# Edges of the SSD scan and plain seams: exponentials of three groups in one stretch, the output norm group by group, token sums and spreads some blocks later in TensorE's order

**Trace summary.** One profiled execution on the slowest core, in us unless ns is written; L12 is line 12 of the kernel. 1 busy time (PEld: TensorE's weight loads), 2 busy tenths in 40 slices (PEclk: granted clock), 3 DMA queues, 4 the chain that ended last, 5 costly groups with the idle time before them and its releaser, 6 DMA issues.

```text
span 2136.4 us, 29134 instructions
## 1 busy us (share of the span) xinstructions
PE 2080.3 (97%) x11436; PEld 1726.1 (81%) x11436; DVE 1296.8 (61%) x2286; ACT 871.3 (41%) x1561; POOL 142.3 (7%) x155
## 2 busy tenths in 40 slices
PE   8999999999999999998899999999999999999998
PEld 6877779888888978886789888888888898888887
DVE  5378757877755687637864877766566365333324
ACT  4267754534431354438733544431231243222221
POOL 0000002000000200004602000000110020000001
PEclk9999999999999999998999999999999999999999
DMA  8110002333356233334422332346322223332332
GB/s 274 62 40 21 21 21 79 108 99 91 95 186 214 86 95 102 94 108 151 135 74 75 98 100 90 98 130 224 132 87 91 87 80 94 94 96 92 89 91 67
DMA packets 69592, 217.56 MB, mean 102 GB/s; under 512 B 8016, under 2 KB 11344, under 8 KB 69200
## 3 DMA queue, kind: packets, MB, share of 16 engines
q1 hardware_dynamic: 67440, 209.34, 30.6%
q10 hardware_dynamic: 2016, 6.36, 1.0%
HBM read 212.32 MB, written 2.23 MB: 100 GB/s over the span
## 4 chain that ended last, share of the span: by engine, by line
PE 84%; DVE 9%; ACT 4%; issue 2%; POOL 1%; DMA 0%; SPq 0%; DVEq 0%; ACTq 0%
PE bank L804 25%; PE bank L808 25%; PE bank L806 25%; DVE pbuf L2089 1%; PE bank L1080 1%; PE bank L749 1%; PE bank L1057 1%; DVE wlo L1786 1%; DVE pbuf L2108 1%; POOL h L699 1%; DVE xlo L1800 1%; PE bank L985 1%; PE bank L1034 1%; DVE tmp L1811 1%; PE bank L796 1%
## 5 line engine op out<-in xcount | busy, mean ns | idle before, releaser
L804 PE MATMUL bank<-xhi,whi 128*128 128x512 f32 (+1 forms) x1848 | 708.2, 383 | 14.5 <-DVE xlo L1800 8.3
L808 PE MATMUL bank<-xhi,wlo 128*128 128x512 f32 (+1 forms) x1848 | 700.4, 379 | 0.0
L806 PE MATMUL bank<-xlo,whi 128*128 128x512 f32 (+1 forms) x1848 | 700.3, 379 | 0.0
L1330 ACT ACTIVATE whi<-raw 128x1024 fp32r<-128x1024 f32 (+1 forms) x321 | 333.3, 1040 | 731.2 <-PE bank L808 706.0
L1786 DVE TENSOR_TENSOR wlo<-raw,whi 128x1024 fp32r<-128x1024 f32 (+1 forms) x321 | 389.9, 1215 | 295.7 <-ACT whi L1330 295.4
L804 PEld LDWEIGHTS bank<-xhi,whi 128*128 128x128 f32 x1848 | 349.7, 189 | 88.5 <-issue 12.0
L808 PEld LDWEIGHTS bank<-xhi,wlo 128*128 128x128 f32 x1848 | 349.7, 189 | 69.8
L806 PEld LDWEIGHTS bank<-xlo,whi 128*128 128x128 f32 x1848 | 350.1, 189 | 67.6
L804 PE MATMUL bank<-hid_hi,whi 128*128 128x512 f32 (+1 forms) x624 | 226.3, 363 | 0.0
L808 PE MATMUL bank<-hid_hi,wlo 128*128 128x512 f32 (+1 forms) x624 | 224.4, 360 | 0.0
L806 PE MATMUL bank<-hid_lo,whi 128*128 128x512 f32 (+1 forms) x624 | 224.4, 360 | 0.0
(11 more groups left out here) (278 smaller groups left out, 2432.6 us busy)
## 6 DMA issues: line engine op xcount, KB each, us to landing
raw<-w SPq DMA_DIRECT2D x297, 512.0 KB, 3.6
ada_w<-w_ada SPq DMA_DIRECT2D x64, 384.0 KB, 4.0
raw<-w SPq DMA_DIRECT2D x24, 384.0 KB, 3.2
row<-cum_rows SPq DMA_DIRECT2D x32, 256.0 KB, 3.7
xbuf<-exp_rows SPq DMA_DIRECT2D x24, 256.0 KB, 3.5
w_k<-w_cmp ACTq DMA_DIRECT2D x1, 2048.0 KB, 10.1
w_v<-w_cmp ACTq DMA_DIRECT2D x1, 2048.0 KB, 9.6
out_t<-h SPq DMA_DIRECT2D x16, 128.0 KB, 1.7
```

The costliest lines, as they stand in the source:

```text
L804: pe.matmul(bk[:, tok], whi[w][:, cols], hi[:, k, tok], start=k == 0, stop=False, skip_group_check=split)
L806: pe.matmul(bk[:, tok], whi[w][:, cols], lo[:, k, tok], start=False, stop=False, skip_group_check=split)
L808: return pe.matmul(bk[:, tok], wlo[w][:, cols], hi[:, k, tok], start=False, stop=last, skip_group_check=split)
L1330: act.activation(whi[g % SLOTS][:, 0:n], raw[g % RAWS][:, 0:n], ACT.Copy).then_inc(s_hi, 1)
```

**Starting point.**

- time, median of 3: 2134.38 us (2130.38 to 2134.99)
- profiled execution, own time: 2138.12 us
- its span: 2136.4 us
- PE busy: 2080.3 us (97%)
- DVE busy: 1296.8 us (61%)
- ACT busy: 871.3 us (41%)
- POOL busy: 142.3 us (7%)
- chain that ended last: PE 84%, DVE 9%, ACT 4%, issue 2%, POOL 1%

**Computes.**

```python
def rms_norm(x, gain): ...            # x * rsqrt(mean(x*x) + 1e-6) * gain

def ssd_scan(x, dt, a, bm, cm):       # per chunk of 128 tokens, 32 heads, 4 groups of 8 heads
    ...
    def step(state, inp):
        x_k, dt_k, b_k, c_k = inp
        acs = jnp.cumsum(dt_k * a_g, axis=1)
        seg = acs[:, :, None] - acs[:, None, :]
        lmat = jnp.exp(jnp.where(causal, seg, -jnp.inf))
        cb = jnp.einsum("blgn,bsgn->blsg", c_k, b_k)
        w = cb[..., None] * lmat * dt_k[:, None]
        y = jnp.einsum("blsgh,bsghp->blghp", w, x_k)
        y = y + jnp.einsum("blgn,bghpn->blghp", c_k, state) * jnp.exp(acs)[..., None]
        decay = jnp.exp(acs[:, -1:] - acs) * dt_k
        state = (state * jnp.exp(acs[:, -1])[..., None, None]
                 + jnp.einsum("bsgn,bsgh,bsghp->bghpn", b_k, decay, x_k))
        return state, y
    ...

def ssd_mixer(h, w_in, ...):
    ...
    y = ssd_scan(x_ssm, dt, a, bm, cm) + d_skip.astype(f32)[:, None] * x_ssm
    y = y.reshape(b, s, SSD_D_INNER) * jax.nn.silu(z.astype(f32))
    yg = y.reshape(b, s, SSD_GROUPS, SSD_D_INNER // SSD_GROUPS)
    yg = yg * lax.rsqrt(jnp.mean(yg * yg, axis=-1, keepdims=True) + RMS_EPS)
    y = (yg.reshape(b, s, SSD_D_INNER) * norm_w.astype(f32)).astype(h.dtype)
    return y @ w_out

def first_block(x, ...):
    for i in range(2):
        m = (nsa_mixer, ssd_mixer)[i](rms_norm(h, gains[0]), ...)
        h = h + rms_norm(m, gains[1])
        f = conv_ffn(rms_norm(h, gains[2]), ...)
        h = h + rms_norm(f, gains[3])
```

**Patch.** In the scan ScalarE makes the exponentials of groups 0, 1 and 2 in one stretch, ahead of the last two gate tiles; the decay of the first chunk's inputs is done by GpSimd alone (8 heads instead of 4); of the two panels that were split just ahead of the scan one is split earlier and one at group 12. The output norm's roots, reciprocals and spreads go group by group, the first two within groups 14 and 15; the last group is gated after three operand blocks. SSD_OUT takes banks 7 and 3 first. In the plain seams TensorE makes the tail's sums and spread one block later, the whole norm's sums three blocks later and its spread three blocks later, and the low part of the fourth panel comes after the last operand instead of between them.

```diff
--- before.py
+++ after.py
...
 IN_RING = (0, 1, 6, 7, 2, 3)
-OUT_BANKS = {"CONV_OUT": (0, 1, 6, 7, 0, 1, 2, 3)}
+OUT_BANKS = {"CONV_OUT": (0, 1, 6, 7, 0, 1, 2, 3), "SSD_OUT": (7, 3, 0, 1, 0, 1, 2, 3)}
 HELD = 4
...
                         spread_row(U)
+                    if U == 10:
+                        sp.wait_ge(s_cv, 40)
                     if U >= 10:
...
                 if g == scan_at + 5:
-                    scan_rows(8, 12)
-                if g == scan_at + 6:
-                    scan_rows(12, 8 * NT + 2)
+                    scan_rows(8, 8 * NT + 2)
                 for half, name in enumerate(("DOWN1", "DOWN2")):
...
             def decay_x(G):
-                c, hs = G // 4, slice(8 * (G % 4) + 4, 8 * (G % 4) + 8)
+                c, hs = G // 4, slice(8 * (G % 4) + (4 if G >= 4 else 0), 8 * (G % 4) + 8)
                 pool.wait_ge(s_xd, G + 1)
                 pool.tensor_tensor(xdec[:, hs, :], xdt[:, hs, :],
-                                   acs[:, 1, c, hs].unsqueeze(2).to_broadcast([P, 4, HD]),
+                                   acs[:, 1, c, hs].unsqueeze(2).to_broadcast([P, 4 if c else 8, HD]),
                                    ALU.mult).then_inc(s_xdec, 1)
...
                     for kb in range(KD):
-                        if q is not None and t == first and kb == KD - 1:
+                        if q is not None and t == first + 1 and kb == 2:
                             sums_before(q)
-                        if q is not None and t == first + 1 and kb == KD // 2:
+                        if q is not None and t == first + 1 and kb == KD - 1:
                             spread(q, None)
...
             def tail_norm(q, name):
-                return [((2, 1), step(sums_after, q, TAIL)), ((2, 3), step(spread_after, q, TAIL, name))]
+                return [((2, 2), step(sums_after, q, TAIL)), ((2, 4), step(spread_after, q, TAIL, name))]
             project_in("UP1", Q_F1_PRE, out_banks_left("NSA_OUT"), in_head=tail_norm(Q_NSA_POST, "NSA_OUT"))
...
                 pe.wait_ge(s_xdec, G + 1)
-                pe.wait_ge(s_xda, G + 1)
+                if c:
+                    pe.wait_ge(s_xda, G - 4 + 1)
                 pe.wait_ge(s_bt, c + 1)
...
                 mm.then_inc(s_gb, 1)
+            def spread_ready(g):
+                pe.wait_ge(s_gn, g + 1)
+                spread_group(g)
             def scan_ahead():
...
                     group_sums(G - 2)
+                if G == 4 * NT - 1:
+                    pe.wait_ge(s_xd, 4 * NT)
+                    spread_ready(0)
                 outputs(G)
...
                     states(G)
+            pe.wait_ge(s_xd, 4 * NT)
+            spread_ready(1)
             group_sums(4 * NT - 2)
-            pe.wait_ge(s_gn, 1)
-            pe.wait_ge(s_xd, 4 * NT)
-            for g in range(3):
-                spread_group(g)
-            pe.wait_ge(s_yk, 4 * NT)
             def last_sums():
                 group_sums(4 * NT - 1)
-            def last_spread():
-                pe.wait_ge(s_gn, 2)
-                spread_group(3)
-            project_out("SSD_OUT", yhi, ylo, Q_SSD_POST, [[]] * 4, between=[(4, last_sums), (8, last_spread)])
+            scan_left = [[(s_stk, 4 * (NT - 1))], [(s_yk, 4 * NT - 1)], [], [], [], [], [(s_yk, 4 * NT)], []]
+            project_out("SSD_OUT", yhi, ylo, Q_SSD_POST, scan_left,
+                        between=[(3, step(spread_ready, 2)), (4, last_sums), (8, step(spread_ready, 3))])
             project_in("UP2", Q_F2_PRE, out_banks_left("SSD_OUT"), in_head=tail_norm(Q_SSD_POST, "SSD_OUT"))
...
                     act.activation(segs(U), segs(U), ACT.Exp, scale=-1.0).then_inc(s_ee, 1)
+            def keep_b(c):
+                act.wait_ge(s_xtp, 5 * c + 1)
+                if c >= 2:
+                    act.wait_ge(s_st, 4 * (c - 1))
+                act.activation(btoks[c % 2][:, :, :].rearrange("p g n -> p (g n)"), bank[1][:, :], ACT.Copy)\
+                    .then_inc(s_bt, 1)
             def first_exps():
                 segment_exps(0)
+                weight_hi(st + 39 + SLOTS)
                 act.activation(acs[:, 1:3, :, :], acs[:, 1:3, :, :], ACT.Exp).then_inc(s_dec, 1)
                 segment_exps(1)
+                keep_b(0)
+                segment_exps(2)
             weight_hi(st + SLOTS + 1)
...
             for c in range(1, 41):
-                if c > 2:
+                if 2 < c < 39:
                     weight_hi(st + c + SLOTS)
...
                 act.wait_ge(s_xd, G + 1)
-                if c:
-                    act.wait_ge(s_st, G - 4 + 1)
+                act.wait_ge(s_st, G - 4 + 1)
                 for hd in range(8 * g, 8 * g + 4):
                 ins.then_inc(s_xda, 1)
-            def keep_b(c):
-                act.wait_ge(s_xtp, 5 * c + 1)
-                if c >= 2:
-                    act.wait_ge(s_st, 4 * (c - 1))
-                act.activation(btoks[c % 2][:, :, :].rearrange("p g n -> p (g n)"), bank[1][:, :], ACT.Copy)\
-                    .then_inc(s_bt, 1)
             def group_square(G):
...
                                zb[:, 4 * g:4 * g + 4, c * P:(c + 1) * P], ACT.Square).then_inc(s_gq, 1)
-            keep_b(0)
-            decay_x(0)
+            def group_roots(g):
+                act.wait_ge(s_gs, 4 * (NT - 1) + g + 1)
+                act.activation(gst[:, 1, 4 * g:4 * g + 4], stat_ps[:, 4 * g:4 * g + 4], ACT.Sqrt,
+                               scale=1.0 / (4 * P), bias=eps).then_inc(s_gr, 1)
             for G in range(4 * NT):
                 c, g = G // 4, G % 4
-                if 2 <= G + 1 < 4 * NT:
+                if 3 <= G + 1 < 4 * NT:
                     segment_exps(G + 1)
-                if G + 1 < 4 * (NT - 1):
+                if 4 <= G + 1 < 4 * (NT - 1):
                     decay_x(G + 1)
+                if G == 4 * (NT - 1):
+                    weight_hi(st + 40 + SLOTS)
+                if G == 4 * NT - 2:
+                    act.activation(small[:, 13:14], small[:, 12:13], ACT.Sqrt)
+                    group_roots(0)
                 if g == 2 and c + 1 < NT - 1:
                     keep_b(c + 1)
+                if G == 4 * NT - 1:
+                    group_roots(1)
                 if G >= 1:
                     group_square(G - 1)
-            act.activation(small[:, 13:14], small[:, 12:13], ACT.Sqrt)
-            group_square(4 * NT - 1)
-            def group_roots(cols, sums):
-                act.wait_ge(s_gs, sums)
-                act.activation(gst[:, 1, cols], stat_ps[:, cols], ACT.Sqrt, scale=1.0 / (4 * P), bias=eps)\
-                    .then_inc(s_gr, 1)
-            group_roots(slice(0, 12), 4 * NT - 1)
             for j in range(NZ):
-                if j == 6:
-                    group_roots(slice(12, 16), 4 * NT)
+                if j == 2:
+                    group_roots(2)
+                    group_square(4 * NT - 1)
+                if j == 7:
+                    group_roots(3)
                 act.wait_ge(s_hid, KF + j + 1)
...
                         low(TAIL, j - 2)
-                    if j == 4:
-                        weight_lo(first + 3)
                 low(TAIL, KD - 2)
                 low(TAIL, KD - 1)
+                weight_lo(first + 3)
                 square_sums(squared, added, first + SLOTS)
...
                     dve.wait_ge(s_xdec, G - 4 + 1)
-                    dve.wait_ge(s_xda, G - 4 + 1)
+                    if c > 1:
+                        dve.wait_ge(s_xda, G - 8 + 1)
                 dve.tensor_tensor(xdt[:, 8 * k:8 * k + 8, :], turned_x(G)[:, :].rearrange("p (h d) -> p h d", h=8),
...
                     weights(0)
-                if 2 < c < 39:
+                if 2 < c < 40:
                     weight_lo(st + c + SLOTS)
...
             x_dt(1)
-            weight_lo(st + 39 + SLOTS)
-            weight_lo(st + 40 + SLOTS)
-            dve.wait_ge(s_cv, 40)
-            for G in range(4 * NT):
+            dve.wait_ge(s_cv, 38)
+            def inverse_roots(g):
+                cols = slice(4 * g, 4 * g + 4)
+                dve.wait_ge(s_gr, g + 1)
+                dve.reciprocal(gst[:, 2, cols], gst[:, 1, cols]).then_inc(s_gn, 1)
+            for G in range(4 * NT - 1):
                 c, g = G // 4, G % 4
+                if G == 4 * NT - 2:
+                    inverse_roots(0)
                 if 2 <= G + 1 < 4 * NT:
                     keep_state(G - 1)
+                if G == 3:
+                    dve.wait_ge(s_cv, 40)
+                if G == 4 * (NT - 1):
+                    weight_lo(st + 40 + SLOTS)
                 gated(G)
...
                     .then_inc(s_xt, 1)
-            def inverse_roots(cols, roots):
-                dve.wait_ge(s_gr, roots)
-                dve.reciprocal(gst[:, 2, cols], gst[:, 1, cols]).then_inc(s_gn, 1)
-            inverse_roots(slice(0, 12), 1)
+            inverse_roots(1)
             for j in range(NZ):
                 g = j // 4
-                if j == 8:
```

(6 more changed lines are left out.)

**Forecast.** TensorE was taken to bound the kernel (97% busy), so only its waits or thin running could be won: 1.5 + 4 + 2.5 = 8 us, from 2134.4 to 2126.4 us, with a range of 2121 to 2131.5 us.

**Outcome.** About level: a run takes 0.29% less time than it did.

| | before | after |
|---|---|---|
| time, median of 11 | 2134.99 us (2130.38 to 2139.81) | 2128.05 us (2126.93 to 2134.12) |
| ratio to before, 95% interval | | 0.9971 (0.9962 to 0.9980) |
| profiled execution, span | 2136.4 us | 2131.4 us |
| PE busy | 2080.3 us (97%) | 2082.2 us (98%) |

The changed kernel is faster by 0.29% (0.20 to 0.38%), that is 6.2 us of 2135 by the ratio; the two medians lie 6.9 us apart. A second timing of it on another occasion (11 runs against 15 of the kernel before) gave 0.9978 (0.9969 to 0.9988), 4.7 us. The prediction was 8 us and 2126.4 us. The executions spread over 7 us and more, with the code the same, so the stretches of the two traces have to be read with care.

A forecast was written before the change was run, and what follows sets the result against it.

The forecast's parts named there:

- VectorE's two low parts leave the start of the scan: Start of the scan: two panel conversions (2.77 us) leave VectorE's path; about 2.7 us won, 1.2 given back, net 1.5 us.
- the panel at group 12: In the scan: one panel split at group 12, where VectorE is nearly full, gives back 1.2 us (half a pair).
- The projection starts 5 us earlier: End of the scan: norm group by group lets the out projection begin near 1065 instead of 1070.0 us; net 4 us.
- VectorE's pace: Out projection after its early start: goes at 1.4 us for a scale and a difference on VectorE.
- the last group's gating: Out projection: the last group's gating (1.8 us), now among VectorE's scales and differences, holds it up by perhaps 1 us.
- The sums of the plain seams are ready some blocks later: Seams: TensorE's waits for sums, 2.3 us in three seams and 1.4 us in the others, go: 3.7 us, 2.5 kept.
- the fourth panel's low part: Plain seams: now last in the seam, it may be waited for, so 2.5 of 3.7 us are kept.
- The strongest way to the other side: GpSimd delays state products in four groups, late panel costs over 1 us in three seams, clock stays low: 2140 us.

**Why the prediction was right, and where its terms were off.**

The gain comes from two places, the end of the scan and the plain seams. With the roots, reciprocals and spreads of the output norm made group by group, and nothing else changed, the kernel took 2133.44 us against 2136.44 us, a ratio of 0.9987 (0.9978 to 0.9995), 2.8 us by the ratio. With the later sums and spreads of the seams alone it took 2134.12 us, 0.9989 (0.9980 to 0.9998), 2.3 us. With the start of the scan alone it took 2134.11 us, 0.9995 (0.9985 to 1.0005), 1.1 us, which is not told from nothing. (The us are the ratios times the median before.) The end is the largest by its median, but the intervals overlap, so the order of the three isn't shown. The three ratios multiplied give 0.9971, and so much was measured for the whole (0.9971, 0.9962 to 0.9980; 0.9978 on another occasion).

The stretches below are read from single traces. Each runs between two marks, the starts of the same two low parts of weight panels in each trace. For the scan they are the one at 958.33 us before and 961.56 us after, ahead of the scan, and the one at 1096.92 and 1092.77 us, behind it. UP1 and UP2 are the first products of the two feed-forwards, SSD_IN is the product ahead of the scan; the seam ahead of each is where the norm is made.

- *VectorE's two low parts leave the start of the scan, 2.7 us won and 1.2 us given back at group 12, net 1.5 us.* Measured 1.1 us, with an interval that includes no gain at all. In the traces the first gating came 17.55 us behind the mark ahead of the scan before (975.88 less 958.33) and 15.09 us after (976.65 less 961.56): 2.5 us earlier. One effect was not in the forecast. GpSimd now decays all 8 heads of the first chunk, 1.04 us a group against 0.61 us in three of four groups before, and meanwhile VectorE's two products with the exponentials of groups 2 and 3 took 2.04 us each time, where two such products took 1.29 us beside an idle GpSimd. The Trainium skill (GPSIMD Engine Reference, section 1, Specifications) says that GpSimd shares its SBUF interfaces with VectorE, with contention where a VectorE instruction has two SBUF inputs; the trace agrees, by 0.75 us in each of these pairs. It did not last: the gating of group 3 came 35.93 us behind the mark before and 33.33 us after, 2.6 us earlier, so waits took the loss up, and it doesn't explain a smaller gain. What the panel at group 12 costs was not measured by itself.
- *The projection starts 5 us earlier, gives back 1 us while it runs, net 4 us.* Measured by time 2.8 us (1.1 to 4.7), so 4 lies inside the interval. The early start is as forecast, and larger: TensorE began the projection 111.6 us behind the mark before, 109.2 us in another trace with the scan's code of before, and 103.3 us after (1064.86 less 961.56), so 5.9 to 8.3 us earlier. The reason for the loss was wrong in the changed kernel. From the start of the projection to the mark behind the scan it took 27.0 us before and 27.9 us after, 0.9 us more, near the 1 us of the forecast. But TensorE waited nowhere in that stretch, neither for VectorE's pace nor for the last group's gating. What came in is a block of 8 spreads of 1.05 us (1069.13 us), which stood ahead of the projection before, so that the 0.9 us was moved and not lost. The wait that was forecast came in other executions: 0.9 us with the end of the scan alone (29.1 us in all), and 1.9 us in one of two traces of the changed kernel with one spread put back (30.1 us in all).
- *The sums of the plain seams are ready some blocks later: 3.7 us, of which 2.5 stay.* Measured 2.3 us. The total was right and the reason for the loss was wrong. The forecast blamed the fourth panel's low part, which comes last in the seam now; no trace shows TensorE waiting for it in these seams. In the traces the seams ahead of UP1 and UP2 gained all. With the seams alone the stretch over UP1 fell from 33.12 to 31.23 us, 1.9 us, and the one over UP2 from 25.08 to 23.30 us, or from 30.66 to 28.57 us read one panel farther, 2.1 us. The seam ahead of SSD_IN gained nothing (63.67 against 63.62 us). That is 3.9 us by stretches and 2.3 us (0.4 to 4.3) by time; which is nearer isn't shown. Ahead of SSD_IN the norm's spread is the first link of VectorE's line of convolutions, and the low part of the seventh panel its last: it started 14.14 us behind the spread in the trace before, in the changed kernel, with the seams alone and with the spread put back. Before, TensorE already waited 0.4 us for it. The waits for the sums that went (0.8 and 0.7 us) only brought TensorE earlier to that panel, and it waited 2.5 us instead. With the spread put back by three blocks for this seam alone and the rest of the change kept, 0.4 us of that wait was left, and the stretch fell to 61.55 us, 2.1 us under the kernel before; the time went to 0.9967 (0.9955 to 0.9980) of the kernel before, beside 0.9978 (0.9969 to 0.9988) for the changed kernel on the same occasion.
- *The strongest way to the other side, GpSimd and a late panel and a low clock together, 2140 us.* Each is there in small (0.75 us a pair, the 2.5 us wait, the clock), none grew to the size that it would have needed.

What stays open is the part of the clock. In both traces of the changed kernel the granted clock fell behind TensorE's 2.5 us wait ahead of SSD_IN, and the stretch took 1.5 us more than with the same wait and no fall. TensorE in the trace of the changed kernel, 776 to 779.9 us, and in the one with the seams alone, 773 to 781 us (busy us of PE, PEld, DVE, ACT, POOL, then the granted clock, DMA share and GB/s):
```profile
776.00:779.90 3.90, 3.90 (x10) 3.08 (x11) 3.79 (x5) 2.08 (x4) 0.00 (x0) 0.56 0.43 134
```
```profile
773.00:781.00 8.00, 7.59 (x33) 6.18 (x34) 7.79 (x11) 4.38 (x7) 0.00 (x0) 1.00 0.40 131
```
A fall behind the same wait thus comes in one execution and not in the other. Ahead of every changed line, in the attention, the same stretch took 46.67 us before, where the granted clock read 1.00 from 284 to 292 us, and 49.20 us in both traces of the changed kernel, where it read 0.57. Over the scan two traces with its code unchanged took 138.59 and 136.21 us. So the single trace overstates the scan's gain: 7.4 us between the two profiled executions, while start and end, each alone, gave 3.9 us together by time. How much of a changed kernel's time is a changed pattern of these falls was not separated.

**What to carry to other kernels.**

- A wait taken away pays only up to the next limit. Before moving a small product later in TensorE's order, follow the line from its result: where it feeds the other engines' longest line (spread, copy, convolution, the next weight panel), the later place costs what the wait did. The same edit was worth 1.9 and 2.1 us in two seams and nothing in the third.
- At the edge between a stage that another engine paces and a product stage, work of that engine moved past the first operands is worth its time, as long as the product stage can hide it: here the product stage began 5.9 to 8.3 us earlier and took 0.9 us more, for 8 small products moved into it.
- Where executions of one kernel spread by 7 us, a difference of 2 us in a stretch that two traces show is no evidence until a trace with the stretch unchanged has been laid beside them.

**What the runs showed of the hardware.**

- The granted clock knows two levels in these traces, 1.00 (2.4 GHz) and 0.50 (1.2 GHz); a value between them is a stretch with some of both. In the scan after it read 0.50 from 981 us on, within a wait of TensorE of 2.3 us (until 982.1 us) that followed one of 0.9 us (until 979.3 us). It read 0.50 again from 1053 us on, in the last two groups, after waits of 1.8 us (until 1050.4 us) and 0.2 us (until 1052.9 us):
```profile
983.00:988.00 5.00, 5.00 (x29) 4.04 (x28) 4.53 (x8) 1.35 (x3) 1.04 (x1) 0.50 0.04 13
1054.00:1059.00 5.00, 4.16 (x25) 3.76 (x23) 4.57 (x12) 2.44 (x6) 0.00 (x0) 0.50 0.02 3
```
  The Trainium skill (TensorE: Matmul & The Clock Gate, What's actually happening) describes a clock that is either 1.2 or 2.4 GHz; these rows at 0.50 and the one at 1.00 above agree.
- The same waits are followed by a fall in one execution and by none in another. TensorE waited 0.7 and 1.2 us ahead of 285 us before and after, with the same code there; the clock then read 1.00 in the one and 0.57 in the other from 284 to 292 us, and the stretch took 46.67 and 49.20 us.
- From UP3 on, in a stretch where TensorE waits nowhere and the granted clock reads 1.00, 54 panels took 292.80 us in two traces (the kernel before and one of the kernel with one spread put back) and 294.00 us in the other six, a step of 0.4% between executions; the clock does not explain it. It is 1.2 us over these panels, and the change does not touch them.
